# State-space preparation on VectorE in pieces within the first feed-forward; seventeen modulation products moved into the second block

### Which function is being tuned?

```python
def swiglu(x, w1, w3, w2):
    return (jax.nn.silu(x @ w1) * (x @ w3)) @ w2
...
def s5_mixer(u, a_re, a_im, log_dt, b_re, b_im, c_re, c_im, d_skip, w_glu, b_glu):
    ...
    lam = lax.complex(a_re.astype(f32), a_im.astype(f32))
    dt = jnp.exp(log_dt.astype(f32))[:, None]
    a_bar = jnp.exp(lam * dt)
    b_coef = (a_bar - 1.0) / lam
...
def first_block(...):
        h = h + 0.5 * swiglu(rmsnorm(h, norm_ffn1[i]), ffn1_w1[i], ffn1_w3[i], ffn1_w2[i])
        z = rmsnorm(h, norm_mix[i]) @ w_in[i]
        ...
        h = h + 0.5 * swiglu(rmsnorm(h, norm_ffn2[i]), ffn2_w1[i], ffn2_w3[i], ffn2_w2[i])
...
def second_block(...):
    silu_c = jax.nn.silu(c)
    silu_cc = jax.nn.silu(c_ctx)
    for l in range(DEPTH_2):
        shift, scale, gate = jnp.split((silu_c @ w_mod[l] + b_mod[l])[:, None, :], 3, axis=-1)
        shift_c, scale_c, gate_c = jnp.split(silu_cc @ w_mod[l] + b_mod[l], 3, axis=-1)
        h = modulate(x, g_pre[l], shift, scale)
        hc = modulate(ctx, g_pre[l], shift_c, scale_c)
```

### Which lines change?

On GpSimd only the narrow operations, two copies and the clearing of buffers stay. The wide preparation goes to VectorE, cut into pieces; each step of the first feed-forward from the sixth on runs one piece where a modulation product stood. So the first feed-forward has five products, the mixer four, the second feed-forward 22, and the other seventeen, all for layer 1, are computed within dk, dq, dv and dg of layer 0 of the second block. Their weights go through two slots in `retz`; GpSimd copies the condition vectors to `retv` beforehand. The modulations of each layer are finished by themselves.

```diff
+EARLY_MODS = 5
+FFN_MODS = [0, EARLY_MODS + 4]
+LATE_MOD = FFN_MODS[1] + FT
...
+        as_mod = lambda v: quarter(v.rearrange("p a b -> p (a b)"))
+        late_mod_slot = lambda m: as_mod(retz[:, 8 + 2 * (m % 2):10 + 2 * (m % 2), :])
+        late_cond = lambda st: as_mod(retv[:, 2 * st:2 * st + 2, :])
...
             if not first:
                 eng.wait_ge(s("mod_used"), m - 1 + body)
-            eng.dma_start(mod_slot(m), mod_stream[m + body]).then_inc(s(f"mod_loaded{m % 2}"), 16)
+            slot = mod_slot(m) if m < LATE_MOD else late_mod_slot(m)
+            eng.dma_start(slot, mod_stream[m + body]).then_inc(s(f"mod_loaded{m % 2}"), 16)
...
                 base = SPLIT[tag, "w1", 0]
-                m0 = 26 * n
+                m0 = FFN_MODS[n]
                 part = lambda m, body=0: high_part(SPLIT_UNITS[base + m], body)
                 part(3)
                 gate(0, UNIT[tag, "w3", 0] + 1)
                 if n == 1:
                     load_mod(act, m0 + 1)
                 part(4)
-                lead = 4 * (1 - n)
+                lead = 8 * (1 - n)
                 for f in range(1, 1 + lead):
                     part(3 * f + 2)
                     gate(f, UNIT[tag, "w3", f] + 1)
                     part(3 * f + 3)
-                    load_mod(act, m0 + f + 1)
+                    if f < EARLY_MODS:
+                        load_mod(act, m0 + f + 1)
                     part(3 * f + 4)
-                if n == 0:
-
-                    act.wait_ge(s("angle_ready"), 1)
-                    act.activation(s5v[:, 7:9, :], s5v[:, 5:7, :], ACT.Sin, scale=TWO_PI).then_inc(s("angle_sin"), 1)
+                    if f == 4:
+
+                        act.wait_ge(s("angle_ready"), 1)
+                        act.activation(s5v[:, 7:9, :], s5v[:, 5:7, :], ACT.Sin, scale=TWO_PI).then_inc(s("angle_sin"), 1)
                 with act.Fori(0, (FT - 2 - lead) // 4) as it:
                     for f in range(1 + lead, 5 + lead):
                         part(3 * f + 2, 12 * it)
                         gate(f, UNIT[tag, "w3", f] + 1 + 12 * it)
                         part(3 * f + 3, 12 * it)
-                        load_mod(act, m0 + f + 1, 4 * it)
+                        if n == 1:
+                            load_mod(act, m0 + f + 1, 4 * it)
                         part(3 * f + 4, 12 * it)
                 part(FU - 1)
                 gate(FT - 1, UNIT[tag, "w3", FT - 1] + 1)
-                if n == 0:
-                    load_mod(act, 22)
...
             act.wait_ge(block2_loaded, 32)
+            load_mod(act, LATE_MOD)
+            load_mod(act, LATE_MOD + 1)
+            late = [LATE_MOD + 2]
+
+            def next_mod(l):
+
+                if l == 0 and late[0] < MODS:
+                    load_mod(act, late[0])
+                    late[0] += 1
...
                     for j in range(4):
                         t_ = 2 * T if part == "dk" else tok
                         take((part, l, j), diffz[:, (0 if part == "dk" else 4) + j, 0:t_], tokens=t_)
+                        if (part, j) > ("dk", 1):
+                            next_mod(l)
                 for tt in range(4):
                     take(("dv", l, tt), diffv[:, tt, :], tokens=BW, unit=("dv", l, 3))
+                    next_mod(l)
                 for j in range(4):
                     take(("dg", l, j), diffz[:, 8 + j, 0:tok], ACT.Silu, tokens=tok)
+                    next_mod(l)
+                while l == 0 and late[0] < MODS:
+                    next_mod(l)
...
+                w, silu = (mod_slot(m), cond_silu) if m < LATE_MOD else (late_mod_slot(m), late_cond)
+                stt(quarter(mod_junk[:, :].bitcast(BF16)), w, 1.0, silu(0), ALU.mult, ALU.mult,
                     accum_out=out_at(0)).then_inc(s("mod_half"), 1)
                 dve.wait_ge(s("mod_half"), m + 1 + body)
-                stt(mod_slot(m), mod_slot(m), 1.0, cond_silu(1), ALU.mult, ALU.mult, accum_out=out_at(1)).then_inc(s("mod_used"), 1)
+                stt(w, w, 1.0, silu(1), ALU.mult, ALU.mult, accum_out=out_at(1)).then_inc(s("mod_used"), 1)
+
+            col = lambda n: s5v[:, n, :]
+            wide = lambda v: v.rearrange("p (a b) -> p a b", b=32)
+            over = lambda n: col(n).unsqueeze(2).broadcast_to([P, NST, 32])
+            along = lambda n: col(n).unsqueeze(2).broadcast_to([P, NST, NC])
+            t512, u512 = flat_u[:, 0:512], flat_u[:, 512:1024]
+            cp = lambda part, k: cpow[:, :, part, 32 * k:32 * k + 32]
+            bp = lambda part, k: wide(bpow[k][:, part, :])
+
+            def input_powers(n):
+
+                def coefficient(dst, x, y, op):
+
+                    tt_(bp(dst, 0), wide(c(x)), over(CR), ALU.mult)
+                    link(tt_(wide(t512), wide(c(y)), over(CI), ALU.mult))
+                    link(tt_(bp(dst, 0), bp(dst, 0), wide(t512), op))
+
+                def power(v, k, half, ops):
+
+                    if half == 0:
+                        tt_(v(0, k), v(0, k - 1), over(LR), ALU.mult)
+                        tt_(v(1, k), v(1, k - 1), over(LR), ALU.mult)
+                        link(tt_(wide(t512), v(1, k - 1), over(QI), ALU.mult))
+                    else:
+                        link(tt_(wide(u512), v(0, k - 1), over(QI), ALU.mult))
+                        tt_(v(0, k), v(0, k), wide(t512), ops[0])
+                        link(tt_(v(1, k), v(1, k), wide(u512), ops[1]))
+
+                b_ops, c_ops = (ALU.subtract, ALU.add), (ALU.add, ALU.subtract)
+                if n == 0:
+                    dve.wait_ge(s("coefs_ready"), 2)
+                    coefficient(0, "b_re", "b_im", ALU.subtract)
+                elif n == 1:
+                    coefficient(1, "b_im", "b_re", ALU.add)
+                elif n < 14:
+                    k = 1 + (n - 2) // 4
+                    if n == 2:
+                        dve.wait_ge(s("outs_ready"), 1)
+                    if (n - 2) % 4 < 2:
+                        power(bp, k, (n - 2) % 2, b_ops)
+                    else:
+                        power(cp, k, (n - 2) % 2, c_ops)
+
+            def turn_tables(half):
+
+                ticks = c("steps", 0, NC).unsqueeze(1).broadcast_to([P, NST, NC])
+                whole = flat_u.rearrange("p (a b) -> p a b", b=NC)
+                if half == 0:
+                    dve.wait_ge(s("fourth_ready"), 1)
+                    link(tt_(sintab, ticks, along(G4), ALU.mult))
+                    link(ts(costab, sintab, 0.25, None, ALU.add))
+                    link(ts(whole, costab, MAGIC, MAGIC, ALU.add, ALU.subtract))
+                else:
+                    link(tt_(costab, costab, whole, ALU.subtract))
+                    link(ts(whole, sintab, MAGIC, MAGIC, ALU.add, ALU.subtract))
+                    tt_(sintab, sintab, whole, ALU.subtract).then_inc(s("turns_ready"), 1)
+                    dve.wait_ge(s("turns_ready"), 1)
+
+            def scan_decays():
+
+                link(dve.tensor_copy(scan_decay, along(R4)))
+                dve.memset(scan_decay[:, :, 0:1], 0.0).then_inc(s("decay_ready"), 1)
...
 
                 base = SPLIT[tag, "w1", 0]
-                m0 = 26 * n
+                m0 = FFN_MODS[n]
                 part = lambda m, body=0: low_part(dve, SPLIT_UNITS[base + m], body)
                 part(2)
                 part(3)
...
                     dve.wait_ge(s("norm2_ready"), 1)
                     dve.reciprocal(s5v[:, DEN, :], s5v[:, DEN, :]).then_inc(s("norm2_inverted"), 1)
                 modulation(m0)
-                lead = 4 * (1 - n)
-                for f in range(1, 1 + lead):
-                    part(3 * f + 2)
-                    gated(f, FT * n + f + 1)
-                    part(3 * f + 3)
-                    modulation(m0 + f)
-                    part(3 * f + 4)
-                with dve.Fori(0, (FT - 2 - lead) // 4) as it:
-                    for f in range(1 + lead, 5 + lead):
-                        part(3 * f + 2, 12 * it)
-                        gated(f, FT * n + f + 1 + 4 * it)
-                        part(3 * f + 3, 12 * it)
-                        modulation(m0 + f, 4 * it)
-                        part(3 * f + 4, 12 * it)
+                if n == 0:
+                    for f in range(1, FT - 1):
+                        part(3 * f + 2)
+                        gated(f, f + 1)
+                        part(3 * f + 3)
+                        if f < EARLY_MODS:
+                            modulation(f)
+                        elif f < EARLY_MODS + 2:
+                            turn_tables(f - EARLY_MODS)
+                        else:
+                            input_powers(f - EARLY_MODS - 2)
+                        part(3 * f + 4)
+                else:
+                    with dve.Fori(0, (FT - 2) // 4) as it:
+                        for f in range(1, 5):
+                            part(3 * f + 2, 12 * it)
+                            gated(f, FT + f + 1 + 4 * it)
```

(111 more changed lines are left out.)

### Where does the old version spend its time?

How to read it: one execution, slowest core, us unless ns; L and a number is a source line. 1 busy time by engine, 2 the same in 40 slices (tenths; PEclk the granted TensorE clock), 3 DMA queues, 4 the chain that set the end, 5 groups by cost and what they waited for, 6 DMA issues and landing times.

```text
span 1724.7 us, 25940 instructions
## 1 busy us (share of the span) xinstructions
PE 1562.5 (91%) x9958; PEld 1369.0 (79%) x9958; DVE 959.6 (56%) x1474; ACT 713.8 (41%) x1201; POOL 216.9 (13%) x193
## 2 busy tenths in 40 slices
PE   7978989789999987998798898999997998988996
PEld 6978989658999976875577777888774887878996
DVE  6899877454888856325532335233326446435554
ACT  5323355164344446235433253222325355445443
POOL 4999100003000031001000000000000010010000
PEclk9989999899999989999998899999998999989998
DMA  8755755305777731321111112333320332314662
GB/s 288 229 169 176 234 169 179 133 26 209 239 238 245 240 120 51 109 87 41 44 61 61 50 61 85 99 110 110 102 82 25 118 108 68 111 59 145 202 203 89
DMA packets 79190, 223.22 MB, mean 129 GB/s; under 512 B 6656, under 2 KB 32256, under 8 KB 78464
## 3 DMA queue, kind: packets, MB, share of 16 engines
q1 hardware_dynamic: 54528, 195.20, 35.2%
q10 hardware_dynamic: 24576, 26.82, 5.0%
HBM read 220.94 MB, written 1.05 MB: 129 GB/s over the span
## 4 chain that ended last, share of the span: by engine, by line
PE 77%; DVE 10%; ACT 5%; DMA 3%; issue 3%; POOL 0%; DVEq 0%; SPq 0%; ACTq 0%
PE ps L468 64%; DVE w_lo L408 3%; DMA ring<-stream 3%; PE ps L478 2%; DVE lnr L1503 1%; ACT area L1306 1%; PE ps L883 1%; PE ps L924 1%; ACT w_hi L1076 1%; PE ps L867 1%; PE ps L941 1%; PE ps L823 1%; DVE area L1970 1%; PE ps L904 1%; DVE area L1798 1%
## 5 line engine op out<-in xcount | busy, mean ns | idle before, releaser
L468 PE MATMUL ps<-hn_hi,w_hi 128*128 128x256 f32 (+1 forms) x1888 | 616.1, 326 | 45.1 <-DVE w_lo L408 19.4
L408 DVE TENSOR_TENSOR w_lo<-ring,w_hi 128x1024 fp32r<-128x1024 f32 (+1 forms) x331 | 412.7, 1252 | 374.8 <-ACT w_hi L1076 371.1
L468 PE MATMUL ps<-hn_lo,w_hi 128*128 128x256 f32 (+1 forms) x1888 | 605.1, 320 | 0.0
L468 PE MATMUL ps<-hn_hi,w_lo 128*128 128x256 f32 (+1 forms) x1888 | 605.0, 320 | 0.0
L1076 ACT ACTIVATE w_hi<-ring 128x1024 fp32r<-128x1024 f32 (+1 forms) x347 | 359.7, 1037 | 413.9 <-DMA ring<-stream 274.6
L468 PEld LDWEIGHTS ps<-hn_hi,w_hi 128*128 128x128 f32 x1888 | 367.4, 195 | 77.8 <-issue 28.1
L468 PEld LDWEIGHTS ps<-hn_lo,w_hi 128*128 128x128 f32 x1888 | 367.3, 195 | 24.0
L468 PEld LDWEIGHTS ps<-hn_hi,w_lo 128*128 128x128 f32 x1888 | 366.3, 194 | 24.4
L1130 ACT ACTIVATE area<-ps 128x512 f32<-128x512 f32 (+1 forms) x164 | 80.7, 503 | 334.5 <-PE ps L468 327.5
L468 PE MATMUL ps<-area_r,w_hi 128*128 128x256 f32 (+1 forms) x512 | 119.2, 327 | 2.9 <-DVE w_lo L408 2.9
L468 PE MATMUL ps<-hid_hi,w_hi 128*128 128x256 f32 x352 | 103.8, 295 | 17.7 <-DVE w_lo L408 17.4
(11 more groups left out here) (290 smaller groups left out, 1818.6 us busy)
## 6 DMA issues: line engine op xcount, KB each, us to landing
ring<-stream SPq DMA_DIRECT2D x359, 512.0 KB, 3.7
mod_at<-mod_stream ACTq DMA_DIRECT2D x46, 512.0 KB, 5.3
pk<-pack ACTq DMA_DIRECT2D x1, 1610.0 KB, 7.3
pk<-pack SPq DMA_DIRECT2D x1, 1549.0 KB, 12.0
h<-x_in SPq DMA_DIRECT2D x1, 1024.0 KB, 4.8
cond_at<-cond SPq DMA_DIRECT2D x2, 512.0 KB, 13.8
mod_at<-mod_stream SPq DMA_DIRECT2D x2, 512.0 KB, 12.2
hc<-ctx_in ACTq DMA_DIRECT2D x1, 1024.0 KB, 9.3
```

The costliest lines, as they stand in the source:

```text
L408: eng.tensor_tensor(lo[:, 0:w], raw, hi[:, 0:w].bitcast(F32), ALU.subtract).then_inc(lo_ready[who], 1)
L468: m = pe.matmul(dst, w_, x_, start=(start and n == 0), stop=(stop and n == 2), skip_group_check=True)
```

### What were the times without the change?

| | |
|---|---|
| median of three executions | 1726.63 us (1720.39 to 1727.83) |
| the profiled execution | 1726.41 us, span 1724.7 us |
| mean granted TensorE clock | 0.955 |

### Did it help?

The kernel needs nearly the same time, 0.47% less.

The changed kernel takes 1714.97 us (median of 20 executions, 1708.93 to 1723.26), the kernel before 1723.01 us (median of 20, 1715.13 to 1731.6). The ratio is 0.9953, 95% interval 0.994 to 0.9966: 8.0 us faster.

The account below looks back on a forecast made before the run. The prediction took VectorE to bound the first feed-forward, with TensorE setting the pace after the change. A 25 us gain less 18.5 us of second-block stalls gave -6.5 us, some microseconds more if the stage's start loosens: 1719 us, range 1706 to 1733.

Parts of the forecast that it names:

- VectorE set the pace of the first feed-forward, and TensorE would after the change: First feed-forward, 225.0 us from norm to sum of squares: VectorE sets the pace; after the change TensorE should.
- That would bring 25 us: First feed-forward: 25 us booked off, set beside the second feed-forward's 198.3 us with the same matmuls and idle GpSimd.
- GpSimd's wide work was what slowed VectorE: First feed-forward: the same VectorE pass takes 2.31 us while GpSimd works on wide tiles, 1.23 us otherwise.
- A gap ahead of dg0: Second block: TensorE waits for a take, load 8, a pass pair and a low part, less the rotation; 6.5 us.
- The 0.7 us that the sum gave to the take: Second block, before dg0: the 0.7 us share of the forecast 6.5 us stall given to taking the first dv tile.
- A gap ahead of rk0: Second block's end: rk0 waits for load 15 behind dg3's take, two pairs, bias step and low part; about 12 us.
- the estimate was 4: Second block: a late load was estimated to land in 4 us in this quiet stretch, against 5.3 on a loaded queue.
- The price of the second block as the sum of the two gaps, 18.5 us: Second block: the stalls before dg0 (6.5 us) and rk0 (about 12 us) give back 18.5 us.
- The sum, -6.5 us and 1719 us: Whole kernel: -25 + 18.5 = -6.5 us, some microseconds more if the stage's start loosens; 1719 us.

### Why was the prediction right, and where its terms were off?

The main cause, outright: relieving VectorE in the first feed-forward is worth 30.7 us (the changed kernel without the seventeen late products took 1690.41 us beside 1721.14 before), and the seventeen late products give about 23 us of it back in the second block, most of it because their loads are issued late and low parts wait behind them. (A low part is what VectorE computes from each unit of weights before TensorE can multiply it; layer 0 of the second block takes its units in the order dk, dq, dv, dg, rk, each numbered from 0.) What is left is 8.0 us: 1714.97 against 1723.01. The traces give the same sum: the first feed-forward shrank by 32.2 us and the second block grew by 24.6, which leaves 7.6.

1. **VectorE set the pace of the first feed-forward, and TensorE would after the change.** Right. Before, from 100 to 150 us, VectorE was busy for 49.15 us and TensorE for 39.60; after, 39.38 and 50.00.

2. **That would bring 25 us.** Right in kind, too small: the stage shrank by 32.2 us in the traces (225.0 to 192.8), and the timed gain is 30.7. The 25 came from setting the stage beside the second feed-forward, 198.3 us, as if that were bare. It was not: the same 1584 matmuls filled 194.0 us there at a granted clock of 0.98, against 190.0 at 1.00 in the first stage of the changed kernel. Of the 32.2 us, 21.4 are time in which TensorE stood still (24.2 us before, 2.8 after); the other 10.8 are the same matmuls in 190.0 us in place of 200.8, at a clock of 1.00 in place of 0.96. Four hundredths of 200.8 are 8 us, so that much is the clock by estimate.

3. **GpSimd's wide work was what slowed VectorE.** Half of it. The passes were slow: 1.23 us in the quiet and up to 2.31 beside GpSimd's wide operations. (The prediction places the 1.23 in the second feed-forward; its row, at 69.08 us, is from the first, just before GpSimd's wide operations begin at 73.61. In the second the passes take 1.22, so the contrast holds.) The prediction named both reliefs but did not say what either was worth alone. With only the preparation moved the stage shrank by 18.9 us; with only the products moved, and GpSimd still slowing the low parts to 1.82 us, by 30.0; with both by 32.2. VectorE was over TensorE's pace by slow passes times too many of them, and either cure takes most of the excess away. So the two gains do not add. TensorE's waits for low parts in the stage were 21.3 us before, 8.4 with the preparation alone moved and 2.4 with the products alone moved.

4. **A gap ahead of dg0, since ScalarE issues that load only behind its first dv take, while VectorE must finish that product before it makes the low part of dg0.** Right, and right in size: 6.5 us were forecast, and TensorE stood still from 708.2 to 714.54, 6.3 us. The trace shows the load (4.34), the two passes (2.5) and the low part (1.15). The 0.7 us that the sum gave to the take, ScalarE's copy out of PSUM, is not in the chain: the load went out at 706.49, as the take began (706.48).

5. **A gap ahead of rk0, since four products stand behind the low part of dg3 and their loads wait for takes.** Right in kind: 12 us were forecast and 10.9 measured (739.2 to 750.13). It is five products and not four, but only the last two stand behind the load that went out with the take of dg3 (739.22), so the sum holds without the others. The late loads landed in 4.2 us (median), the estimate was 4.

6. **The price of the second block as the sum of the two gaps, 18.5 us.** Too small, and this is the step that missed. The two gaps measured 17.2 us, slightly less than forecast, but the price is 24.6 us in the traces and about 23 timed. The term left out is TensorE's clock, which had fallen from 2.4 to 1.2 GHz by the end of each gap. After the first gap the granted clock is 0.50 for 5 us: twelve matmuls start 0.43 us apart in place of 0.23, and the four dg units take 24.65 us in place of 21.8, 2.9 us more. After the second gap the 24 matmuls of rk0 take 7.61 us in place of 5.45 (granted clock 0.63 over its first 5.4 us), and from the start of rk0 over the next 120 us the changed kernel loses 5.4 us in all, at a granted clock of 0.89 in place of 0.96. (The units ahead of the first gap went 0.9 us faster than before.) That this goes with the late products shows in all the traces: the three kernels with late products take 122.3, 121.7 and 121.7 us from rk0 on, the three without them 116.9, 116.8 and 116.8. Why the clock stays lower so long after the gap is open. The Trainium skill, in "TensorE: Matmul & The Clock Gate", section "Wait — 56ns, not 53.3ns?", gives 426.7 and 215.7 ns from start to start of a 512-column matmul at the two levels. The trace agrees with the first and shows 227 ns for the second.

7. **The sum, -6.5 us and 1719 us.** Measured -8.0 and 1714.97. Both terms were too small, the gain by about 6 us timed (7 in the traces) and the price by about 4.5 (6), and the errors nearly cancel, which is luck. The prediction's absolute figure also started from 1726 us, the median of three executions, where twenty gave 1723.01. The closeness of the total says less than the two gaps, each of which was found by the order of waits in the code.

That the load order makes the larger part of the price, and not VectorE's work: with the late loads issued by GpSimd as soon as a slot was free, and everything else as in the changed kernel, the gap ahead of dg0 vanished, the one ahead of rk0 fell to 5.6 us and the time to 1702.4 us. About 9 us over the kernel without late products stay (ratios 0.9872 and 0.9821, good to some 8 us); in the traces it is 10.6. Of these, 5.7 us lie ahead of rk0, where TensorE waits 5.6 us for a low part behind the last five products, whose loads still have two slots only. The other 4.9 lie behind rk0, whose 24 matmuls take 8.27 us in place of 5.45. Whether low parts of the rk units made ahead of the last five products would close the rest was not tried.

### What carries over to other kernels?

Work moved from a stage that one engine limits into another with "idle" engines can be free only if its loads are issued independently of that stage's results, and even then about 9 us stayed here. VectorE had the time, but the load stood in ScalarE's queue behind the wait for a copy out of PSUM, and the preparation of the next weights stood behind the product: a loop from TensorE over ScalarE's queue, the DMA and VectorE back to TensorE. Before two reliefs of the same engine are made together, try each alone: the preparation alone gave a ratio of 0.9915, better than both together at 0.9953 by about 6.5 us, though the two intervals overlap slightly, as it had nothing to give back. And price a gap of several microseconds in TensorE at more than its length: here 6.3 us of standing still cost 2.9 us more in the matmuls after it, and 10.9 us went with 5.4 more. The gain counts the same way: about a quarter of what the first stage won (by estimate 8 of 32.2 us) is matmuls that ran at a higher clock once the waits between them were gone.

### What did the runs show of the hardware?

Which of VectorE's operations GpSimd slows depends on their operands. Before, from 75 to 180 us:

```profile
L408 DVE TENSOR_TENSOR w_lo<-ring,w_hi 128x1024 fp32r<-128x1024 f32 x27 | 50.7, 1900 | 2.0 <-ACT w_hi L1076 2.0
L1535 DVE TENSOR_TENSOR hid_lo<-area,hid_hi 128x256 fp32r<-128x256 f32 x9 | 11.0, 1219 | 0.3
L1533 DVE CAST hid_hi<-area 128x256 fp32r<-128x256 f32 x9 | 6.1, 681 | 0.3
L1531 DVE TENSOR_TENSOR area<-area,ps 128x256 f32<-128x256 f32 x9 | 3.7, 407 | 0.0
```

After, from 75 to 180 us, with GpSimd silent from 79 us on:

```profile
L415 DVE TENSOR_TENSOR w_lo<-ring,w_hi 128x1024 fp32r<-128x1024 f32 x38 | 46.5, 1226 | 19.7 <-ACT w_hi L1084 18.7
L1624 DVE TENSOR_TENSOR hid_lo<-area,hid_hi 128x256 fp32r<-128x256 f32 x13 | 5.8, 448 | 0.4
L1620 DVE TENSOR_TENSOR area<-area,ps 128x256 f32<-128x256 f32 x13 | 5.5, 419 | 1.1 <-ACT area L1101 0.8
L1622 DVE CAST hid_hi<-area 128x256 fp32r<-128x256 f32 x13 | 4.1, 312 | 0.4
```

The operations with both inputs in SBUF went from 1226 to 1900 ns and from 448 to 1219: about 0.7 to 0.8 us more at both lengths, so the short one suffers more for its size. With GpSimd's wide operations kept and the products moved they took 1823 and 990 ns. The cast went from 312 to 681. The one that reads a PSUM bank as its second input did not change (419 and 407). The Trainium skill, in "SBUF — State Buffer", section "Who interferes with whom", says that an operation with two SBUF inputs contends with a GpSimd instruction that reads SBUF, as does a copy or cast in a two-port mode, and that one with at most one SBUF input outside those modes does not. The trace agrees on the first and the last; the cast slowed too, though no trace here shows in which mode it ran.

Single executions of one kernel scatter with TensorE's clock: of twenty of the changed kernel the slowest had 1723.26 us at a mean granted clock of 0.950 and the fastest 1708.93 us at 0.962, a spread wider than the change's effect.
